# Five cached-value buffers, two groups of twelve value tiles, and moved projection and transpose units in a one-core hybrid decoder step

**Profile.** How to read it: one execution, slowest core, us unless ns; L and a number is a source line. 1 busy time by engine, 2 the same in 40 slices (tenths; PEclk the granted TensorE clock), 3 DMA queues, 4 the chain that set the end, 5 groups by cost and what they waited for, 6 DMA issues and landing times.

```text
span 1848.9 us, 24930 instructions
## 1 busy us (share of the span) xinstructions
PE 1756.2 (95%) x10208; PEld 1626.4 (88%) x10208; DVE 1047.0 (57%) x1471; ACT 459.1 (25%) x900; POOL 73.7 (4%) x133
## 2 busy tenths in 40 slices
PE   5999989999999998989878999999999999999999
PEld 5899989999988888889646889899899899899897
DVE  5688888788987676585504432433433433424425
ACT  5111122323433364512102322111111111111110
POOL 0000000000000011120210000000000000000000
PEclk9999999999999999999998999999999999999999
DMA  6112233334342347874553012222222222222232
GB/s 192 47 58 59 92 120 119 99 104 151 102 143 85 139 132 227 289 261 154 188 183 102 1 46 92 91 92 91 92 91 91 91 92 91 91 91 86 92 107 102
DMA packets 156486, 211.53 MB, mean 114 GB/s; under 512 B 9091, under 2 KB 127011, under 8 KB 155604
## 3 DMA queue, kind: packets, MB, share of 16 engines
q1 hardware_dynamic: 145971, 134.01, 23.5%
q0 software_dynamic: 10416, 76.16, 11.0%
HBM read 180.04 MB, written 74.80 MB: 138 GB/s over the span
## 4 chain that ended last, share of the span: by engine, by line
PE 83%; DVE 7%; DMA 4%; DVEq 2%; SPq 1%; issue 1%; ACT 1%; ACTq 0%; POOLq 0%
PE ps L717 19%; PE ps L718 19%; PE ps L719 19%; PE ps L1163 4%; PE ps L1161 4%; PE ps L1162 4%; DVE conv L1524 2%; PE ps L1083 2%; PE ps L1085 2%; PE ps L1084 2%; DMA vc<-cache_kv_w 1%; PE ps L931 1%; PE ps L984 1%; DMA qb<-scr_q 1%; SPq L487 1%
## 5 line engine op out<-in xcount | busy, mean ns | idle before, releaser
L717 PE MATMUL ps<-xhi,whi 128*128 128x352 f32 x1200 | 407.0, 339 | 8.8 <-DVEq L1580 7.3
L719 PE MATMUL ps<-xhi,wlo 128*128 128x352 f32 x1200 | 389.6, 325 | 0.0
L718 PE MATMUL ps<-xlo,whi 128*128 128x352 f32 x1200 | 389.2, 324 | 0.0
L717 PE MATMUL ps<-nhi,whi 128*128 128x352 f32 x1056 | 341.3, 323 | 0.0
L718 PE MATMUL ps<-nlo,whi 128*128 128x352 f32 x1056 | 339.0, 321 | 0.0
L719 PE MATMUL ps<-nhi,wlo 128*128 128x352 f32 x1056 | 338.6, 321 | 0.0
L1524 DVE SCALAR_TENSOR_TENSOR conv<-u,vec,conv 128x1024 f32<-128x1024 f32 x240 | 308.3, 1285 | 25.2 <-issue 10.6
L1480 DVE TENSOR_TENSOR wlo<-raw,whi 128x1024 fp32r<-128x1024 f32 x126 | 153.5, 1220 | 250.4 <-ACT whi L1251 242.2
L717 PEld LDWEIGHTS ps<-xhi,whi 128*128 128x128 f32 x1200 | 229.3, 191 | 19.6 <-DVEq L1580 7.8
L718 PEld LDWEIGHTS ps<-xlo,whi 128*128 128x128 f32 x1200 | 229.6, 191 | 4.4 <-issue 0.2
L719 PEld LDWEIGHTS ps<-xhi,wlo 128*128 128x128 f32 x1200 | 229.1, 191 | 0.0
(11 more groups left out here) (224 smaller groups left out, 2005.6 us busy)
## 6 DMA issues: line engine op xcount, KB each, us to landing
kv_sample<-cache_kv_w POOLq DMA_DIRECT2D x32, 1022.0 KB, 6.2
raw<-w_in SPq DMA_DIRECT2D x50, 512.0 KB, 4.6
raw<-w_gate_up SPq DMA_DIRECT2D x44, 512.0 KB, 3.9
scr_z<-zt SPq DMA_DIRECT2D x34, 528.0 KB, 3.2
qb<-scr_q POOLq DMA_DIRECT2D x24, 512.0 KB, 5.7
raw<-w_down SPq DMA_DIRECT2D x22, 512.0 KB, 4.2
kc<-cache_kv_w POOLq DMA_DIRECT2D x16, 512.0 KB, 7.1
vc<-cache_kv_w POOLq DMA_DIRECT2D x16, 512.0 KB, 4.0
```

Source lines behind the costliest of these rows:

```text
L717: pe_mm(out, wh, rhs_hi, start=first, stop=False)
L718: pe_mm(out, wh, rhs_lo, start=False, stop=False)
L719: return pe_mm(out, wl, rhs_hi, start=False, stop=last)
```

**Old kernel.**

| | before |
|---|---|
| median of three runs | 1847.29 us (1845.04 to 1847.80) |
| profiled execution, its own time | 1850.66 us |
| its span in the profile | 1848.9 us |
| TensorE (PE) busy | 1756.2 us, 95% |
| VectorE (DVE) busy | 1047.0 us, 57% |
| ScalarE (ACT) busy | 459.1 us, 25% |
| GpSimd (POOL) busy | 73.7 us, 4% |
| mean granted TensorE clock | 0.982 |

**Task.**

```python
def window_attn_sample(q, ext_k, ext_v, window, dil):      # per group: (128,1), (512,4), (2048,16)
    idx = L + jnp.arange(S)[:, None] - dil * jnp.arange(J + 1)[None, :]
    kg, vg = ext_k[:, idx], ext_v[:, idx]
    s = jnp.einsum('bshd,bsjhd->bshj', q, kg) * ATT_SCALE
    lse = jax.nn.logsumexp(s, axis=-1)
    p = jnp.exp(s - lse[..., None])
    return jnp.einsum('bshj,bsjhd->bshd', p, vg), lse

def merge_and_ffn(x, o_att, c, ga, gb, ...):
    a = o_att.reshape(*o_att.shape[:-2], D_ATT_OUT) @ w_att          # 256 -> 1024
    cb = jax.nn.silu(layer_norm(c, conv_ln_w, conv_ln_b)) @ w_conv_out
    h = jax.nn.sigmoid(ga) * a + jax.nn.sigmoid(gb) * cb
    x = x + h @ w_out                                                # 1024 -> 1024
    gu = rms_norm(x, norm_ffn_w) @ w_gate_up                         # 1024 -> 2 x 2816
    g, up = gu[..., :D_FF], gu[..., D_FF:]
    return x + (jax.nn.silu(g) * up) @ w_down
```

**Modification.** Two more value buffers lie in a region that the second chunk's gates use, so the fourth value load waits until that chunk is split (`s_hlo`), and they have semaphores of their own. The 24 value tiles stand in two groups of twelve behind output tiles 0 and 1. The turn of the sample's result stands in the middle of output tile 2. Output tile 3 stands where tile 4 stood, between the two halves of the third chunk's att units, and tile 4 follows the last att unit. The first two quarters of the second half's output weights are loaded once the values are done. The turns of normalised tiles 7 and 8 follow the first and the second chunk of the first feed-forward unit; before, tile 7's preceded the first chunk and tile 8's followed it.

```diff
+    vc += [at(f"vc{3 + i}", [P, DEC_S, GW], F32, S4 + i * D * 4) for i in range(2)]
...
-    UNITS = [("att", c * KT + j) for c in range(2) for j in range(KT)] + [("out", t) for t in range(4)]
-    UNITS += [("att", 2 * KT + j) for j in range(4)] + [("out", 4)] + [("att", 2 * KT + j) for j in range(4, KT)]
-    UNITS += [("out", o) for o in range(5, DNG)]
-    N_EARLY = UNITS.index(("out", 5))
-
-    VTILES = [0] * 16 + [8, 8, 8]
+    UNITS = [("att", c * KT + j) for c in range(2) for j in range(KT)] + [("out", t) for t in range(3)]
+    UNITS += [("att", 2 * KT + j) for j in range(4)] + [("out", 3)] + [("att", 2 * KT + j) for j in range(4, KT)]
+    UNITS += [("out", o) for o in range(4, DNG)]
+    N_EARLY = UNITS.index(("out", 4))
+
+    VTILES = [0] * 16 + [12, 12]
...
         for t in range(KT - 5, KT):
             residual_load(t)
+        wo_load(1, 0, 2)
         sp.wait_ge(s_oT2, 1)
...
         sp.wait_ge(s_hlo, NCH * KT)
         sp.wait_ge(s_a, NCH * KT)
-        wo_load(1)
+        wo_load(1, 2, 4)
...
         for n in range(NB):
-            if n >= 3:
-
-                pool.wait_ge(s_kcf, n - 3 + 1)
-            cache_tile(vc[n % 3], s_kc[n % 3], 1, n % NG, n // NG)
+            if n == 3:
+
+                pool.wait_ge(s_hlo, 2 * KT)
+            if n >= 5:
+
+                pool.wait_ge(s_kcf, n - 5 + 1)
+            cache_tile(vc[n % 5], s_vc[n % 5], 1, n % NG, n // NG)
...
-            pe.wait_ge(s_kc[n % 3], 16 * ((NB + n) // 3 + 1))
+            pe.wait_ge(s_vc[n % 5], 16 * (n // 5 + 1))
...
             for k in range(KT):
+                if k == KT // 2 and r == V_END + 1:
+                    sample_turn()
                 nc.tensor.matmul(dst, hhi[:, k, tok], wohi[half][:, k, :], start=k == 0, stop=False)
...
-            if r == V_END + 1:
-                sample_turn()
             if kind == "out":
                 if i >= NT + 2:
                     turn_norm(i - NT - 2)
-        turn_norm(NT - 2)
-
...
-                if i == 0 and t == 0 and c == 0:
-                    turn_norm(NT - 1)
+                if i == 0 and t == 0 and c < 2:
+                    turn_norm(NT - 2 + c)
...
-        for t in range(5, NT):
+        for t in range(4, NT):
             residual(0, t)
-            wo_lo(1, t - 5)
+            if t >= 5:
+                wo_lo(1, t - 5)
```

More of the change, by code:

```diff
@@ L264, in build @@
     s_ost2 = [sem(f"s_ost2{i}") for i in range(3)]
+    s_vc = [sem(f"s_vc{i}") for i in range(5)]
     s_kc = [sem(f"s_kc{i}") for i in range(3)]
@@ L273, in build @@
     s_ht, s_hhi, s_hlo = sem("s_ht"), sem("s_hhi"), sem("s_hlo")
-    s_wo = [[sem(f"s_wo{h}{q}") for q in range(4)] for h in range(2)]
+    s_wo = [sem(f"s_wo{q}") for q in range(4)]
     s_woh, s_wol, s_nfw = sem("s_woh"), sem("s_wol"), sem("s_nfw")
@@ L344, in build @@
     TAP0 = KT * TAPS_GLU + 6 * NG * TAPS_QKV
-    UNITS = [("att", c * KT + j) for c in range(2) for j in range(KT)] + [("out", t) for t in range(4)]
-    UNITS += [("att", 2 * KT + j) for j in range(4)] + [("out", 4)] + [("att", 2 * KT + j) for j in range(4, KT)]
-    UNITS += [("out", o) for o in range(5, DNG)]
-    N_EARLY = UNITS.index(("out", 5))
-    VTILES = [0] * 16 + [8, 8, 8]
+    UNITS = [("att", c * KT + j) for c in range(2) for j in range(KT)] + [("out", t) for t in range(3)]
[3 more added lines that the diff above has]
+    VTILES = [0] * 16 + [12, 12]
     V_END = len(VTILES) - 1
-    assert sum(VTILES) == NB and UNITS[V_END] == ("out", 2)
+    assert sum(VTILES) == NB and UNITS[V_END] == ("out", 1)
     w_in = a["w_in"][0]
@@ L542, in att_gate_load, with wo_load @@
             sp.dma_start(sga[c % 2][:, :, :], scr_z[6 * NG:6 * NG + 2 * KT:2, :, c * CH:(c + 1) * CH].rearrange("j p t -> p j t")).then_inc(s_sga[c], 16)
-        def wo_load(h):
-            for q in range(4):
+        def wo_load(h, q0=0, q1=4):
+            for q in range(q0, q1):
                 src = a["w_out"][0][q * 256:(q + 1) * 256, h * 512:(h + 1) * 512].rearrange("(k p) f -> p k f", p=P)
-                sp.dma_start(woraw[h][:, 2 * q:2 * q + 2, :], src).then_inc(s_wo[h][q], 16)
+                sp.dma_start(woraw[h][:, 2 * q:2 * q + 2, :], src).then_inc(s_wo[q], 16)
         def ffn_load(n):
@@ L983, in cache_values @@
                 w = ptz[:, g - 1, DEC_S * b + s, :] if g else ptz0[:, b, :]
-                mm = nc.tensor.matmul(dst, w, vc[n % 3][:, s if g else DEC_S - 1, :], start=b % 2 == 0 and g == 0,
+                mm = nc.tensor.matmul(dst, w, vc[n % 5][:, s if g else DEC_S - 1, :], start=b % 2 == 0 and g == 0,
                                       stop=b % 2 == 1 and g == NG - 1 and s == DEC_S - 1, skip_group_check=True)
@@ L1340, in wo_hi @@
         def wo_hi(h, q):
-            act.wait_ge(s_wo[h][q], 16)
+            act.wait_ge(s_wo[q], 16 * (h + 1))
             act.copy(wohi[h][:, 2 * q:2 * q + 2, :], woraw[h][:, 2 * q:2 * q + 2, :]).then_inc(s_woh, 1)
```

**After the run.** The edit saved 1.2% of the run time.

The changed kernel takes 1827.09 us (median of four runs, 1822.37 to 1829.56) against 1847.39 us for the kernel before beside it: a ratio of 0.9884, 95% interval 0.9864 to 0.9904. It is faster by 20.3 us; the profiled spans differ by 21.2 us (1827.7 against 1848.9).

A forecast was written before the change was run, and what follows sets the result against it. TensorE was taken to bound the kernel almost everywhere; terms of -12, -1, -3.8, -2, -4.6, about -2.5 and +1.5 gave about -24 us, 1823 us, taken as 1825 us for stretched landings, between 1816 and 1836 us.

The forecast's parts named there:

- Output tile 4 behind the last att unit: At output tile 5: its 3.8 us wait for the last projection units' low half goes, -3.8 us, and -2 us of clock.
- The turns of tiles 7 and 8: First feed-forward chunks: filling tile 7's wait gives -4.6 us, clock about -2.5 us; tile 8's turn ahead of third chunk, +1.5 us.
- Two waits that would stay: The waits of the third chunk's first att unit and ahead of the second half's first output tile stay; no gain counted.
- The value buffers: At the cached values: five buffers in place of three cut 14.6 us of wait to 2.5: -12 us, -1 for clock.

**Why the prediction was right in direction and range, and where a step missed.**

The prediction was 1825 us, between 1816 and 1836; the median is 1827.1 us. The cause of the 20.3 us is that three idle stretches of TensorE were filled or shortened. By marks in the two traces, 8.5 us came from the value stretch (from output tile 0 to the third chunk's first att unit, where TensorE waits for cached values), 6.8 us from the stretch behind it (to the second half's first output tile, where output tile 5 had waited), and 4.9 us from the turns (from there to the third chunk of the first feed-forward unit). The last 1.0 us of the spans' 21.2 lies ahead of anything that the change touches. For each stretch one edit was also undone alone in the changed kernel: with three value buffers the value stretch grew by 7.0 us (1833.9 us in all), with tile 4 back between the att units its stretch grew by 5.8 us (1833.2 us), with tile 7's turn back ahead of the first feed-forward chunk that stretch grew by 5.5 us (1834.7 us). Together that is 18.3 us, against the 20.2 us that the three stretches gave; 1.5 us of the value stretch is not shown to come from the buffers.

- **Output tile 4 behind the last att unit: right.** The step said that the 3.8 us wait of tile 5 would go, with 2 us of clock behind it. It gave 6.8 us: the wait is gone, and so is the lower clock, which had cost more than the 2 us: three output tiles took 19.4 us behind the gap, and 5.6 us each where it was filled. Where tile 5 starts, the granted clock is 1.00, the 2.4 GHz level, in place of 0.83. It had fallen each time this gap was there (0.50 in the first 4.1 us behind it in the kernel before, 0.72 in 6.2 us with tile 4 put back), and not where it was filled. The Trainium skill's "TensorE: Matmul & The Clock Gate", section "What's actually happening", says that the throttled state of 1.2 GHz is the default and activity releases it. By that rule, filling a gap pays twice, and the trace agrees here: the 3.8 us wait was worth 6.8 us.

- **The turns of tiles 7 and 8: the place right, the sizes less so.** The step said -4.6 us of wait, -2.5 us of clock and +1.5 us for tile 8's turn standing right ahead of the third chunk, which needs it: -5.6 in all. The stretch gave 4.9 us, and the clock there is 1.00 in place of 0.66. Tile 7's turn still waits 0.7 us behind the first chunk, which the step had at nothing, and the third chunk waits 0.8 us, not 1.5: that the two add up to the 1.5 us is luck. From the 4.9 us, the old wait and the new ones, an estimate of 1.8 us is left for the clock.

- **Two waits that would stay: right.** The third chunk's first att unit waits 1.6 us (1.8 before), since the sample's low half still follows a residual on VectorE, and the second half's first output tile waits 2.8 us, as before.

- **The value buffers: the mechanism right, the size not.** The step said that five buffers hold 7.3 us of TensorE's work, more than the 6.2 us until a freed buffer is loaded and used again, so that 2.5 us of the 14.6 us wait would be left: -12 us, with 1 us of clock. The wait that was left measured 7.3 us, and the stretch gave 8.5 us. The step that failed is that it counted five buffers from the start of the group. The two new ones lie in the second chunk's gates, and the fourth load waits until VectorE has split that chunk. The edit shows this hold, and the sum put it at nothing. In the changed kernel's trace the split ends at 902.7 us, 3.3 us after the values began at 899.4 us, and TensorE had used up the first three tiles at 903.5 us. Six loads then went out together between 903.0 and 907.1 us, and TensorE waited 2.0 and 1.7 us at once, and again later. The 1 us of clock did not come either: over the value groups the mean granted clock was 0.97 before (900 to 960 us) and 0.96 after (900 to 945 us).

- **Why the rest was not a lack of rate.** With the two buffers placed where two residual tiles go, nothing held the fourth load: the wait for values fell to 2.1 us and the value stretch from 59.7 to 53.6 us, with the loads at 227 GB/s in the group's first 20 us against 203 GB/s in the changed kernel. The kernel took 1823.4 us, but its runs overlap with those of the changed kernel. So 5.2 of the 7.3 us went with the hold, and the 2.1 us that stayed are near the 2.5 us that the prediction left for stretched landings. The 260 GB/s that it asked for were not needed: 227 GB/s and then 154, in the two stretches of 20 us, left no more than the 2.1 us of wait. Landings did stretch: the median of a 512 KB load was 4.0 us with three buffers before, 6.0 us after, and 5.2 us without the hold. By "DMA: Bandwidth & Descriptors" of the Trainium skill, section "Anatomy of one DMA", a load has a fixed cost of about 2.0 us beside its bytes at 436 GB/s, an estimate of 3.2 us for one of 512 KB. The medians here, of loads with others in flight, lie above it.

The terms were -13, -5.8 and -5.6 us, about -24, of which 2 us were taken back for stretched landings, though the 2.5 us of wait in the first term stood for these already. By marks in the two traces they measured -8.5, -6.8 and -4.9 us, with -1.0 us from ahead of the change: the buffers' term was far off, by 4.5 us. That the total still came within 2.1 us of the median is in part luck: the 2 us taken back, the 1.0 us too little on tile 5 and the 1.0 us ahead of the change made up for most of it. That last 1.0 us is of the size in which traces differ by themselves: in the four altered kernels output tile 0 starts between 890.9 and 893.3 us, in the changed one at 893.6 us.

**What to carry to other kernels.**

A new buffer counts only from the time at which its place in memory comes free: look for what its first load waits for, and put it where the earlier user is done before the stage starts. A unit that depends on nothing recent, placed behind a producer's last piece, hides the chain that the next unit waits for, and here it saved the lower clock behind the gap too. If a term of a sum rests on a count (buffers, tiles in flight), check that the count holds at the stage's start, not only in its steady state.

**What the runs showed of the hardware that was not expected.**

Short scattered waits can bring the lower clock level too: in the kernel before, after waits of 2.0, 0.6 and 2.0 us among value matmuls, ten of them took 4.03 us, where ten took 2.29 us at the first group's start, and the granted clock from 920 to 940 us was 0.91. They do not always: with three buffers under the two groups of twelve, twelve waits of up to 2.0 us, 14.3 us in all, left the clock at 1.00 from 898 to 950 us. Nor does the same wait cost the same clock each time: behind the first group's waits (1.9 to 2.0 us, then 1.4 to 1.8 us) the granted clock from 900 to 920 us was 0.91 in the changed kernel and 0.83 with tile 7's turn put first, which changes nothing there. With five buffers that nothing held, and waits of 2.1 us in all, the granted clock from 898 to 938 us was 1.00.
